# The Newton step of each head's inverse root moved from VectorE to GpSimd, and VectorE's work reordered in the differential heads

**Profiler page.** How to read it: one execution, slowest core, us unless ns; L and a number is a source line. 1 busy time by engine, 2 the same in 40 slices (tenths; PEclk the granted TensorE clock), 3 DMA queues, 4 the chain that set the end, 5 groups by cost and what they waited for, 6 DMA issues and landing times.

```text
span 2386.6 us, 28397 instructions
## 1 busy us (share of the span) xinstructions
PE 2319.7 (97%) x10296; PEld 1885.1 (79%) x10296; DVE 1271.9 (53%) x1802; ACT 750.9 (31%) x1014; POOL 76.6 (3%) x57
## 2 busy tenths in 40 slices
PE   4999999999999999899999999999999999999997
PEld 3568888878887788788888888888888888888886
DVE  7978988866666675543333333333333333333344
ACT  3233343354545422331221221221221322222332
POOL 0011110100101000000000000000000000000000
PEclk9999999999999999999999999999999999999998
DMA  9956677722222574222222222222222232222222
GB/s 383 400 196 215 234 259 246 250 94 80 74 84 69 187 274 170 75 97 97 97 97 97 97 97 97 91 102 96 96 96 95 91 100 93 98 96 97 96 90 96
DMA packets 90628, 328.21 MB, mean 138 GB/s; under 512 B 10065, under 2 KB 10577, under 8 KB 89937
## 3 DMA queue, kind: packets, MB, share of 16 engines
q1 hardware_dynamic: 89568, 326.41, 39.1%
q10 hardware_dynamic: 1008, 1.13, 0.1%
HBM read 323.31 MB, written 4.19 MB: 137 GB/s over the span
## 4 chain that ended last, share of the span: by engine, by line
issue 60%; PE 31%; DVE 6%; ACT 1%; DMA 1%; POOL 0%; DVEq 0%; POOLq 0%; SPq 0%; ACTq 0%
PE bank L411 9%; PE bank L415 9%; PE bank L412 9%; DVE ada_sb L901 2%; PE bank L521 1%; DVE prob L901 1%; DVE w_lo L894 1%; PE bank L487 1%; PE bank L434 1%; DVE ssq L953 0%; DMA xy<-x_t 0%; PE bank L512 0%; DMA prob<-ada 0%; DVE hf L933 0%; PE bank L467 0%
## 5 line engine op out<-in xcount | busy, mean ns | idle before, releaser
L411 PE MATMUL bank<-act_hi,w_hi 128*128 128x512 f32 x2112 | 835.6, 396 | 15.0 <-DVE act_lo L940 7.8
L412 PE MATMUL bank<-act_lo,w_hi 128*128 128x512 f32 x2112 | 826.9, 392 | 0.0
L647 ACT ACTIVATE w_hi<-raw 128x1024 fp32r<-128x1024 f32 x392 | 414.1, 1056 | 909.6 <-PE bank L415 857.8
L894 DVE TENSOR_TENSOR w_lo<-raw,w_hi 128x1024 fp32r<-128x1024 f32 x392 | 490.5, 1253 | 318.0 <-ACT w_hi L647 305.0
L415 PE MATMUL bank<-act_hi,w_lo 128*128 128x512 f32 x2112 | 521.7, 389 | 0.0
L411 PEld LDWEIGHTS bank<-act_hi,w_hi 128*128 128x128 f32 x2112 | 399.2, 189 | 105.3 <-issue 20.2
L412 PEld LDWEIGHTS bank<-act_lo,w_hi 128*128 128x128 f32 x2112 | 399.2, 189 | 83.6 <-issue 1.7
L415 PEld LDWEIGHTS bank<-act_hi,w_lo 128*128 128x128 f32 x2112 | 396.4, 188 | 82.4
L411 PE MATMUL bank<-u_hi,w_hi 128*128 128x512 f32 x1024 | 399.9, 391 | 0.0
L412 PE MATMUL bank<-u_lo,w_hi 128*128 128x512 f32 x1024 | 398.7, 389 | 0.0
L1273 DVE SCALAR_TENSOR_TENSOR xy<-bank,modr,xy 128x512 f32 (+1 forms) x144 | 108.1, 751 | 422.3 <-PE bank L415 422.3
(11 more groups left out here) (131 smaller groups left out, 1114.5 us busy)
## 6 DMA issues: line engine op xcount, KB each, us to landing
raw<-weights SPq DMA_DIRECT2D x400, 512.0 KB, 3.3
ada_sb<-ada SPq DMA_DIRECT2D x172, 512.0 KB, 5.3
prob<-ada SPq DMA_DIRECT2D x20, 512.0 KB, 6.8
xy<-x_t SPq DMA_DIRECT2D x16, 512.0 KB, 6.0
out<-rows_out SPq DMA_DIRECT2D x4, 1024.0 KB, 5.9
decay_sb<-decay SPq DMA_DIRECT2D x7, 256.0 KB, 2.6
silu_c<-c_row SPq DMA_DIRECT2D x1, 1024.0 KB, 5.2
rot_sb<-rot ACTq DMA_DIRECT2D x2, 256.0 KB, 6.9
```

What stands on the lines that cost most here:

```text
L411: pe.matmul(acc[:], stationary, hi, start=first, stop=False)
L412: pe.matmul(acc[:], stationary, lo, start=False, stop=False)
L647: nc.scalar.activation(w_hi[:, w], raw[:, r], ACT.Copy).then_inc(hi_ready, 1)
L894: nc.vector.tensor_tensor(w_lo[:, w], raw[:, r], w_hi[:, w].bitcast(F32), ALU.subtract).then_inc(lo_ready, 1)
```

**Old kernel.**

| what | value |
|---|---|
| time, median of 3 runs | 2388.86 us (2388.76 to 2389.87) |
| the profiled execution | 2388.76 us, span 2386.6 us |
| TensorE matmul busy | 2319.7 us (97%) |
| VectorE busy | 1271.9 us (53%) |
| ScalarE busy | 750.9 us (31%) |
| GpSimd busy | 76.6 us (3%), 57 instructions |
| mean granted clock of TensorE | 0.994 of full speed |

**Computes.**

```python
proj = modulate(rms_norm(x, norm1_w), sh1, sc1) @ w_in
rq, rk, rv, rg, dq, dk, dv = jnp.split(proj, split_pts, axis=-1)
# 8 retention heads
y_ret = retention_chunkwise(rotary(rq), rotary(rk), rv, log_gamma)
y_ret = (y_ret - mu) * lax.rsqrt(var + GN_EPS) * ret_gn_w * silu(rg)
# 8 differential heads: a = softmax(q1 k1^T) - lam * softmax(q2 k2^T), causal
y_dif = diff_attention(rotary(dq), rotary(dk), dv, lam)
y_dif = y_dif * lax.rsqrt(jnp.mean(y_dif * y_dif, axis=-1, keepdims=True) + GN_EPS)
y_dif = y_dif * diff_subln_w * (1.0 - lam_init)
x = x + g1 * (concat(y_ret, y_dif) @ w_out)
x = x + g2 * (square(relu(modulate(rms_norm(x, norm2_w), sh2, sc2) @ w1)) @ w2)
return rms_norm(x, final_norm_w)
```

**Change tried.**

`refine_root` leaves VectorE's list (three instructions a head) and enters GpSimd's list, after `rest_k`, with four instructions a head, because there it is written with plain tensor-tensor and tensor-scalar operations. In the differential heads `rest_w` now stands ahead of `tops1` and `tops2` and no longer behind them, and `finish_dif` moves from slot 3 to slot 1, behind `tops2` and ahead of `factors`. The same reordering is made where the last head is woven into the output projection. A wait in `clamp_o` falls away, as `finish_dif` is now ahead of it in the same list.

```diff
-            def refine_root(hp):                       # on VectorE
-                dve.wait_ge(rs0_ready, hp + 1)
-                nc.vector.scalar_tensor_tensor(rs1, ve, -0.5, rs0, ALU.mult, ALU.mult).then_inc(newton, 1)
-                dve.wait_ge(newton, 2 * hp + 1)
-                nc.vector.tensor_tensor(rs1, rs1, rs0, ALU.mult).then_inc(newton, 1)
-                dve.wait_ge(newton, 2 * hp + 2)
-                nc.vector.scalar_tensor_tensor(rs1, rs1, 1.5, rs0, ALU.add, ALU.mult).then_inc(rs_ready, 1)
...
             def finish_ret(hp):
-                refine_root(hp)
                 dve.wait_ge(rs_ready, hp + 1)
...
             def clamp_o(hp):
                 dve.wait_ge(o_done, hp + 1)
-                if not isinstance(hp, int) or hp > NRET:
-                    dve.wait_ge(y_dif_ready, hp - NRET)
...
             def finish_dif(hp):
-                refine_root(hp)
+
                 dve.wait_ge(rs_ready, hp + 1)
...
             def head_dif(h, s0):
                 for j in range(6):
-                    if j == 0:
-                        tops1(h - 1)
-                    if j == 1:
-                        tops2(h - 1)
                     if j == 3:
                         diff_strips(h - 1)
                     rest_w(s0 + (j + 1))
-                    if j == 3 and not (isinstance(h, int) and h == NRET + 1):
-                        finish_dif(h - 2)
                     if j == 0:
+                        tops1(h - 1)
                         rest_v(h - 1)
                     if j == 1:
+                        tops2(h - 1)
                         if isinstance(h, int) and h == NRET + 1:
                             finish_ret(h - 2)
+                        else:
+                            finish_dif(h - 2)
                         factors(h - 1)
...
             for j in range(8):                          # last head, in the output projection
+                if j < 7:
+                    rest_w(Count(C_OUT + j + 1))
                 if j == 0:
                     tops1(hp)
                 if j == 1:
                     tops2(hp)
-                if j < 7:
-                    rest_w(Count(C_OUT + j + 1))
-                if j == 1:
+                    finish_dif(hp - 1)
                     factors(hp)
...
                 if j == 3:
                     diff_strips(hp)
-                    finish_dif(hp - 1)
...
+            def refine_root(hp):                       # on GpSimd
+                pool.wait_ge(rs0_ready, hp + 1)
+                nc.gpsimd.tensor_tensor(rs1, ve, rs0, ALU.mult).then_inc(newton, 1)
+                pool.wait_ge(newton, 3 * hp + 1)
+                nc.gpsimd.tensor_tensor(rs1, rs1, rs0, ALU.mult).then_inc(newton, 1)
+                pool.wait_ge(newton, 3 * hp + 2)
+                nc.gpsimd.tensor_scalar(rs1, rs1, -0.5, 1.5, ALU.mult, ALU.add).then_inc(newton, 1)
+                pool.wait_ge(newton, 3 * hp + 3)
+                nc.gpsimd.tensor_tensor(rs1, rs1, rs0, ALU.mult).then_inc(rs_ready, 1)
...
                 rest_k(h)
+                refine_root(h - 1)
...
             square_rest(NRET + NDIF - 1)
+            refine_root(NRET + NDIF - 1)
```

**Estimate beforehand.** The prediction took TensorE to set the time in the head stages. It summed new delays of 8 + 2 + 1.8 to about 11 us and predicted 2399 us, range 2391 to 2405, with slower at 0.77.

**Outcome.** Change in run time: +0.67%.

| what | before | after |
|---|---|---|
| time, median | 2389.06 us | 2404.60 us (2403.34 to 2406.96) |
| ratio, 95% interval | 1 | 1.0067 [1.0055, 1.008] |
| span of the profiled execution | 2386.6 us | 2402.7 us |
| VectorE busy, instructions | 1271.9 us, 1802 | 1274.5 us, 1754 |
| GpSimd busy, instructions | 76.6 us, 57 | 178.9 us, 121 |

The medians are of 4 runs each; the ratio is taken over 21 runs of the changed kernel (2403.34 to 2408.06 us). The changed kernel is slower by 15.5 us. VectorE has 48 instructions fewer (3 for each of 16 heads) and is still not less busy.

A forecast was written before the change was run, and what follows sets the result against it.

The forecast's parts named there:

- The saved VectorE work buys nothing.: Retention heads: three VectorE operations fewer per head, about 0.7 us apiece, buy next to nothing, as VectorE delays no matmul there.
- The maxima start 1.75 us late.: Differential heads: with rest_w (1.23 us) ahead, the row maxima start at about 571.9 instead of 570.14, 1.75 us later.
- `combine` comes 3.4 us later, and the wait falls on `turn_diff` behind a slack of 2.1 us: 1.3 us in each head.: Six differential heads: late softmax and second rest_w ahead of tops2 delay combine; TensorE waits about 1.3 us each, 8 us.
- the predicted chain: Differential heads: late softmax, late rounding and rest_w ahead of tops2 make factors, second term and combine about 3.4 us later.
- GpSimd beside VectorE has no price.: Differential heads: the prediction's sum has no term for GpSimd's operations slowing VectorE's.
- The first and the last head cost 1 us each.: First and last differential heads: 1 us of new TensorE waiting each, beside the six heads' 8 us.
- The last Newton step delays the output projection by 1.5 to 2 us.: End of last head: four exposed GpSimd operations, about 1.35 us each, delay the output projection's last operand 1.5 to 2 us.
- The predicted terms (8 + 2 + 1.8): Added time: 8 us in six differential heads, 2 for the first and last, 1.8 at the last head's end.

**Why the prediction was right in direction and short in size.**

The prediction said 2399 us (2391 to 2405); the measured time was 2404.60 us, 15.5 us slower than before. The main cause of the measured outcome is that the differential heads' first row maxima (`tops1`) stand behind `rest_w` in slot 0: with that one call put back ahead of it, and everything else as changed, the kernel took 2392.93 us, and a steady head (from one `turn_diff` to the next) 40.14 us and not 41.79. Of the other 3.5 us its trace has 3.2 between the last `turn_diff` and the first residual of the output projection, where the last head's Newton step on GpSimd holds an operand.

- **The saved VectorE work buys nothing.** Right. From 160 to 470 us TensorE waited for nothing before the change, and 1.5 us in four turns of v after it; up to the first differential `turn_diff` the changed kernel is 0.23 us later. What the prediction did not see is that VectorE itself won nothing either: 48 operations of about 0.69 us left it, 33 us, yet its busy time went from 1271.9 to 1274.5 us, as operations that stayed ran longer while GpSimd was busier (the 128x1024 dot products of the retention heads took 1.51 us for 1.29 on average, 170 to 470 us).
- **The maxima start 1.75 us late.** Right as far as it went: with GpSimd's Newton step held back they started 573.02 - 571.27 = 1.75 us behind the scores, 0.05 us before. In the changed kernel it was 2.0 us, and the maxima's last operation took 0.86 us for 0.17.
- **`combine` comes 3.4 us later, and the wait falls on `turn_diff` behind a slack of 2.1 us: 1.3 us in each head.** This step failed in its place and its working, and its size came out by luck. The first that waits for the late softmax is not `turn_diff` but `dif_scores2`, the second part of the scores, which writes the banks that the softmax reads. Before, the scores ended at 569.75 + 0.34 = 570.09, the second of the two widest exponentials of the softmax at 573.49 + 0.68 = 574.17, and `dif_scores2` started at 575.68: a slack of about 1.5 us.

```profile
569.75 0.34 PE L487 MATMUL bank<-k_hi,q_lo 64*128 64x384 f32 x2
...
573.49 0.68 ACT L732 ACTIVATE prob<-bank,ntop 128x512 f32<-128x512 f32 x1
...
575.68 0.38 PE L487 MATMUL bank<-k_hi,q_hi 64*128 64x256 f32 x2
```

A lateness of 2.6 us overran it: `dif_scores2` waited 1.19 us a head, and `turn_diff` only the 0.15 us that were then left. Together that is 1.34 us, the 1.3 us of the prediction, but two errors met in it. By the order alone, with GpSimd's Newton step held back, `combine` ended 588.30 + 1.94 - 571.27 = 18.97 us behind the scores, before 584.55 + 1.94 - 570.09 = 16.40: 2.6 us later and not 3.4. In the changed kernel it ended 589.98 + 1.93 - 572.02 = 19.89 us behind them, 3.5 us later, and the difference is GpSimd's. The later second maxima (`tops2` in slot 1), on which the predicted chain rests, are worth only 0.4 us a head: with `tops2` alone put back a head took 41.38 us. The head grew by 1.64 us, 0.3 more than its waits; these 0.3 us stand in no wait that the profile lists.
- **GpSimd beside VectorE has no price.** This was left out of the sum, and it is the larger half of a steady head's loss. With the Newton step still on GpSimd, but held until the maxima were out, a head took 40.83 us: 0.95 of the 1.64 us are GpSimd's, 0.69 the order's. By itself GpSimd's step does no harm to a steady head: with both maxima ahead of `rest_w` again a head took 40.14 us, since 0.4 us more on the maxima's last operation fits into 1.5 us of slack. The order uses the slack up, and GpSimd's delay is then added on top. The sign of it stood in the trace before: in these heads a product in the rotation of q took 0.69 us, the same product in the rotation of k 1.81 us, where it started 0.03 us behind a GpSimd subtraction (VectorE's row, then GpSimd's).

```profile
599.44 1.81 DVE L974 TENSOR_TENSOR rot_b<-rot_b,rot_sb 128x512 f32<-128x512 f32 x1
```

```profile
599.41 1.29 POOL L1387 TENSOR_TENSOR sq_lo<-sq_head,sq_hi 128x512 fp32r<-128x512 f32 x1 [8.16 <-ACT sq_head L708]
```

- **The first and the last head cost 1 us each.** Mis-sized: up to the first `turn_diff` it was 0.23 us, on the way to the last one 3.51 us. There `act_lo` and `rest_w` ahead of the maxima ran beside GpSimd's Newton step (two `act_lo` took 2.48 us for 1.28, `w_lo` 1.63 for 1.22). TensorE waited 1.66 us for `act_lo`, 1.55 before, and within 9 us another 1.49 us at `dif_scores2`; behind that the granted clock was 0.57 of full speed from 791 to 795 us, most of the stretch at 1.2 GHz, and matmuls in it lasted 0.63 us for 0.39. The fall does not follow every time: with the last head's Newton step alone back on VectorE the same two waits (1.65 and 1.47 us) left the clock at 1.00, and the way took 43.78 us for 41.75 before. By that comparison about 1.5 of the 3.51 us are the clock's.
- **The last Newton step delays the output projection by 1.5 to 2 us.** The mechanism held, and the delay nearly: the last operand came 1.43 us later (a wait of 2.84 us for 1.41). Behind the longer wait the clock fell as well, to 0.74 and 0.83 in two stretches of 4 us (part of each at 1.2 GHz), and the term became 2.99 us. With that one Newton step back on VectorE the kernel took 2401.80 us, 2.8 us less, the clock stayed at 1.00, and the way from the last `turn_diff` to the first residual took 33.1 us for 35.9. Whether the clock falls behind such a wait was not the same in every trace; what decides it stays open.

Of the 16.1 us between the two spans, 9.64 are the six heads, 3.51 the last head's way to `turn_diff`, 2.99 the end of the last head, 0.23 the stages ahead, and 0.27 came back later. The predicted terms (8 + 2 + 1.8) add up to 11.8 us and not 11, and 2399 us is 10.1 us above the time before. They lacked the slow clock twice, about 1.5 us each time, and had the 8 us for steady heads near their 9.64 only because too much for the order met nothing for GpSimd.

The order alone cannot be given one price. With `rest_w` moved ahead of the maxima in the kernel before and nothing else, the kernel took 2405.44 us and a head 42.25 us on average, with waits at `dif_scores2` from 0.30 to 1.67 us. By its timeline `finish_dif` with its Newton step then sat in slot 3 on a VectorE that was already late, and the clock fell in three places; which of the two costs how much was not run apart. With `finish_dif` in slot 1 and GpSimd kept off the maxima a head lost 0.69 us. What the move of `finish_dif` and that of the Newton step are each worth under the new order was not run apart either.

**What to carry to other kernels.**

When an operation is moved ahead of the start of a long chain, find every reader of what comes late, releases of buffers included, and compare the lateness of each with its own slack; here a softmax 2.6 us late met 1.5 us at the bank's next writer, ahead of the 2.1 us at the data's next reader. Work moved to GpSimd was not off VectorE's back here (busy 1274.5 us for 1271.9 with 48 operations fewer): look at what VectorE does beside it, and keep it out of the short operations that other engines wait for. A wait that grew by 1.43 us on TensorE cost 2.99 us where the clock fell behind it.

**What the runs showed of the hardware that was not expected.**

A VectorE operation of 4 elements per partition (`ntop`, the last one of the maxima), 0.17 us by itself, ended 0.03 us after the GpSimd operation beside it (577.34 and 577.31) and so lasted 0.86 us. With both maxima put back ahead of `rest_w` it lasted 0.55 us and ended 0.02 us after another, shorter GpSimd operation (573.32 and 573.30). So it reads as an operation that stood, not as one that ran slower. With GpSimd's step moved away it lasted 0.17 us again. By the Trainium skill's page "SBUF — State Buffer", section "SBUF: two separate sides", VectorE and GpSimd share one pair of SBUF ports under an exclusive lock; of a GpSimd operation and a VectorE operation that has two inputs in SBUF (while GpSimd's reads SBUF) or runs in a two-port mode, the one that starts first keeps the pair for its whole instruction. The trace agrees for GpSimd's second Newton operation, which took 2.16 us (from 573.09) beside `w_lo` with its two inputs, where the first took 1.29 us (from 571.72), and with `ntop` ending together with GpSimd's operation; that `ntop`, which has one input, runs in a two-port mode is shown by no run here.
